# A streaming encoder layer on eight cores: rows loaded alone, shared row statistics, reordered first tiles and gates, and a triangular solve on half the columns

## The chip, the cores and the metric

The kernel runs on the 8 cores of one Trainium2 chip. Every core has the same program, its own share of the output rows, and reads all weights itself. The metric is the device time of the slowest core in microseconds; the time before is the median of three runs. Each core has TensorE (PE, with its weight loads shown as PEld), VectorE (DVE), ScalarE (ACT), GpSimd (POOL) and SyncE (SP); each works off its own queue in order, and semaphores tie the queues together. Here SP issues the weight transfers, and POOL the small loads and the stores.

## The reference

One layer of a hybrid encoder for 256 prompt rows and 8 streams of 16 rows. All is float32, D_MODEL is 2048.

```python
xp, xs = layer_norm(x_prompt, ...), layer_norm(x_sample, ...)     # entry norm
proj = h @ w_in_l                       # fq fk fv, forget gates, gq gk gv, two GDN gates, gz
fo = rms_norm(softmax(q k^T * HEAD_DIM**-0.5 + c_q - c_k, masked) v)       # 8 FoX heads
# 8 gated-DeltaNet heads: conv of width 4, silu, l2 norm, then the delta rule
ia = where(strict, (k b) k^T * decay, 0) + eye
u = triangular_solve(ia, v b);  w = triangular_solve(ia, k b exp(gcum))
out = concatenate([fo, go]) @ w_out
x = layer_norm(ALPHA * x + out);  x = layer_norm(ALPHA * x + swiglu(x))
```

Outputs are y for both groups, the new keys, values and log gates, the DeltaNet states and the last rows ahead of the convolution.

## The kernel before, in words

A core computes keys and values for all 256 prompt rows and its own stream's 16 (272 columns, KV), and everything else for its own 48 rows (plus 3 halo rows and one of padding: 52, OWN). x comes in three row tiles: 0 and 1 are 128 prompt rows each, 2 is the 52 own rows; 308 columns together.

**Weights.** All weights stream as pieces of 128 x 1024 (512 KB), in the order of PIECE_OF. A piece goes into a slot (`raw` has three; others open when regions come free, the ones in `over_xs` when the last key/value tile is done), ScalarE copies it to `w_hi` (`split_act`, L395), VectorE subtracts to get `w_lo` (`split_dve`, L402), and TensorE multiplies with both. Key/value tiles take two pieces each: `kv_piece` (L424) makes 8 x 3 products of 128 weight columns with 272 columns of `xs_hi`/`xs_lo`, the stationary copies of the normed rows. Blocks for own rows run in `own_piece` (L455). SP starts the transfer into a slot when VectorE has split what was there.

**Entry.** VectorE takes the row tiles in the order 2, 0, 1: statistics, a reciprocal root by small steps (`row_rsqrt`, `rsqrt`), and a scaling of the whole row. Then TensorE turns the 16 groups of 128 columns (`entry_pe`, L622, three transposes each, six banks). ScalarE takes the even groups (L678) and VectorE the odd ones (L664) through gain and bias; per four groups ScalarE makes `xs_hi` (L683) and VectorE `xs_lo` (L668), and each then splits one weight piece.

**Gates.** After piece 1 TensorE multiplies the gate weights (`gates_pe`, L632), VectorE copies the result out (L694, L695), TensorE turns it (L637), and `gates_dve` and `gates_act` work out the log gates. `sums_pe` (L741) then makes running sums, `sums_dve` (L759) copies them.

**Ticks.** The rest of the mixer hangs on ticks, `tick_at(g)`: every second piece each engine does the mixer's step of that tick behind the piece. One tick holds a key head's convolution (`conv_dve`, `tanh_act`, `silu_dve`) and the turn of an earlier head (`kturn_pe`).

**Solve.** The unit lower triangle is inverted by doubling, levels 1 to 6 (`LEVELS` is 7), for 16 blocks of 128 x 128 and, up to level 3, a block of the stream: `az_pe` (L990) multiplies A with U, `az_dve` (L997) masks into Z, `uz_pe` (L1006) multiplies with T, `uz_dve` (L1014) subtracts from U and turns U into T (L1017, by VectorE up to level 4); ahead of level 6 TensorE and ScalarE turn T (L1026, L1031).

Of the kernel before, what the change touches and what calls it, by code (L numbers as in the profile page):

```python
# [24 lines left out]
ALU = mybir.AluOpType  # L25
# [47 lines left out]
            for i in range(KD // UNITS if tile else (KD if n < B_DOWN else KF) // KPP)]  # L73
PIECES = len(PIECE_OF)
# [69 lines left out]
G_GATES = 1  # L144
# [4 lines left out]
for _name, _width in (("id", P), ("lp", P), ("up", P), ("ls", P), ("us", P), ("lv", LEVELS * P),  # L149
                      ("strict", 2 * P), ("strict_s", P), ("head", H), ("ms", NQ), ("own", 2 * NQ), ("mt", 2 * NQ),  # L150
                      ("mneg", NQ), ("hneg", H), ("sm", NQ), ("fold", 96), ("fm", KV + P), ("halo", 1)):
    LAYOUT[_name] = (NC, _width)
    NC += _width


def constants(core):
# [18 lines left out]
    for n in range(LEVELS):  # L175
        s = 1 << n
        below = (row // (2 * s) == col // (2 * s)) & (row // s % 2 == 1) & (col // s % 2 == 0)
        levels.append(below if n == 0 else below.T)
# [23 lines left out]
def encoder_layer(nc, d):  # L202
# [11 lines left out]
    with top:  # L214
# [105 lines left out]
        Z = carve(region_z, 0, 2 * H + 1, P)  # L320
        A10T = carve(region_z, 0, H, P)
# [13 lines left out]
        row_stats, row_mean, row_rstd = carve(region_vn, 0, 3, 4, 6), carve(region_vn, 72, 3, 2), carve(region_vn, 78, 3, 3)  # L335
# [16 lines left out]
        lv = [const("lv", slice(n * P, (n + 1) * P)) for n in range(LEVELS)]  # L352
# [142 lines left out]
        def weights_sp(sp):  # L495
# [118 lines left out]
        def entry_pe(pe):  # L614

            pe.wait_ge(sem("ident_in"), 16)
            pe.wait_ge(sem("rows_scaled"), 3)
            for k in range(KD):
# [5 lines left out]
                last.then_inc(sem("rows_turned"), 1)  # L624

# [14 lines left out]
        def row_rsqrt(dve, t):  # L640

            n = ROWS[t]
            y, x, tmp = (row_rstd[0:n, t, j:j + 1] for j in range(3))
            dve_link(dve, nc.vector.tensor_scalar(x, row_mean[0:n, t, 1:2], 1e-5, None, ALU.add))
            rsqrt(dve, y, x, tmp)

        def entry_dve(dve):
            V = nc.vector
            V.memset(cv, 0.0)
            for t in X_ORDER:  # L650
# [5 lines left out]
                dve_link(dve, V.bn_aggr(row_mean[0:n, t, :], row_stats[0:n, t].rearrange("p j s -> p (j s)")))  # L656
                row_rsqrt(dve, t)
                V.tensor_scalar(x_rows[t], x_rows[t], row_mean[0:n, t, 0:1], row_rstd[0:n, t, 0:1], ALU.subtract, ALU.mult)\
                    .then_inc(sem("rows_scaled"), 1)
            dve.wait_ge(sem("vecs_in"), 16)  # L660
            for q in range(4):
# [7 lines left out]
                split_dve(dve, q)  # L669
# [3 lines left out]
        def entry_act(act):  # L673
            act.wait_ge(sem("vecs_in"), 16)
            for q in range(4):
# [8 lines left out]
                split_act(act, q)  # L684
# [4 lines left out]
        def gates_dve(dve):  # L689
# [3 lines left out]
            dve.wait_ge(sem("gates_ps"), 1)  # L693
            V.tensor_copy(gate_rows[:, 0:PROMPT], bank[4][0:48, 0:PROMPT])  # L694
            V.tensor_copy(tiles(gate_rows[:, PROMPT:], H), bank[4][0:48, PROMPT:KV].unsqueeze(1).broadcast_to([48, H, NS]))\  # L695
                .then_inc(sem("gate_rows"), 1)
# [8 lines left out]
                                   op1=ALU.max).then_inc(sem("mag"), 1)  # L705
            dve.wait_ge(sem("lnmag"), 1)
# [17 lines left out]
            dve_link(dve, V.tensor_reduce(beta[:, 2, 0:1], beta_s, AX, ALU.add))  # L724

# [255 lines left out]

        def az_pe(pe, n):
# [3 lines left out]
            for g, at in groups(n):  # L986
                if n > 1:
                    pe.wait_ge(sem("u_ready"), before_level(n - 1) + g + 1)
                for m, j in enumerate(range(at.start, at.stop)):
                    last = nc.tensor.matmul(bank[2 + g][:, m * P:(m + 1) * P], a_tile(j), U[:, j, :], start=True, stop=True)  # L990
                last.then_inc(sem("z_ps"), 1)

        def az_dve(dve, n):
            for g, at in groups(n):
                dve.wait_ge(sem("z_ps"), before_level(n) + g + 1)
                m = at.stop - at.start
                nc.vector.tensor_tensor(Z[:, at, :], tiles(bank[2 + g][:, 0:m * P], m),  # L997
                                        lv[n].unsqueeze(1).broadcast_to([P, m, P]), ALU.mult).then_inc(sem("z_ready"), 1)

        def uz_pe(pe, n):  # L1000
            if n == LEVELS - 1:
                pe.wait_ge(sem("t_copied"), H // 2)
            for g, at in groups(n):
                pe.wait_ge(sem("z_ready"), before_level(n) + g + 1)
                for m, j in enumerate(range(at.start, at.stop)):
                    last = nc.tensor.matmul(bank[2 + g][:, m * P:(m + 1) * P], T[:, j, :], Z[:, j, :], start=True, stop=True)  # L1006
# [13 lines left out]
        def t_turn_pe(pe, g):  # L1020
# [554 lines left out]
        with nc.Block() as block:  # L1575
# [15 lines left out]
            def _(pe):  # L1591
# [56 lines left out]
            def _(act):  # L1648
# [28 lines left out]
                for g in range(PIECES):  # L1677
# [23 lines left out]
            def _(dve):  # L1701
# [14 lines left out]
                def tick(t):  # L1716
                    if t < FKT:
                        conv_dve(dve, t)
                    if t in steps:
# [6 lines left out]
                    if t < FKT:  # L1726
                        silu_dve(dve, t)
# [108 lines left out]
```

## Time and profile before

| | us |
|---|---|
| median of 3 runs | 889.64 (888.32 to 891.05) |
| profiled execution | 889.59 |
| its span, slowest core | 887.8 (cores 881.0 to 887.8) |
| TensorE busy | 765.0 |
| VectorE busy | 679.8 |
| ScalarE busy | 502.2 |

Times in the rows are microseconds from the start of the span. A busy TensorE is not TensorE at its peak, since products are pipelined. The chain of waits follows the work that ended last back to the start, and names at each step what was waited for.

### The profile page before, as it was taken

The numbers are of one execution on the slowest core, as the hardware profiler recorded it, in microseconds if no ns is written. First come the engines' busy times: TensorE is split into PE (matmuls) and PEld (weight loads), VectorE is DVE, ScalarE is ACT, GpSimd is POOL, SyncE is SP. The second block draws the span as 40 slices with busy tenths as digits, with TensorE's granted clock in tenths as the row PEclk, the third lists the DMA queues.
The fourth block names the chain that finished last, engine by engine and source line by source line (L and its number), as shares of the span: only waits on it lengthen the run. The fifth ranks groups of instructions, "written<-read, shape, count | busy, mean of one in ns | idle before, by whom it ended". The sixth has DMA issues, their size and how long they took to land.

```text
span 887.8 us, 11214 instructions; the slowest of 8 cores (881.0 to 887.8 us)
## 1 busy us (share of the span) xinstructions
PE 765.0 (86%) x4226; PEld 616.0 (69%) x4226; DVE 679.8 (77%) x933; ACT 502.2 (57%) x694; POOL 37.3 (4%) x61
## 2 busy tenths in 40 slices
PE   0889999999998998989886999888888798787875
PEld 0579999999988997867665666655455565455543
DVE  6667788876895437574898999987788787777776
ACT  0545554442334345445675788876676676666662
POOL 1030010100000003200000000000000000000000
PEclk9989999999999999899898899999999998997998
DMA  8224544453554445997999999999999999999991
GB/s 261 90 92 143 177 147 142 136 183 110 190 159 138 140 144 169 329 326 272 307 336 347 311 337 347 321 342 346 325 344 342 326 344 340 325 347 341 330 354 45
DMA packets 48279, 224.27 MB, mean 253 GB/s; under 512 B 5725, under 2 KB 6525, under 8 KB 35629
## 3 DMA queue, kind: packets, MB, share of 16 engines
q1 hardware_dynamic: 46721, 218.51, 73.6%
q0 software_dynamic: 1504, 5.04, 1.8%
q8 instruction: 33, 0.54, 0.2%
q14 instruction: 21, 0.17, 0.1%
HBM read 219.78 MB, written 3.76 MB: 252 GB/s over the span
## 4 chain that ended last, share of the span: by engine, by line
PE 40%; DMA 32%; DVE 23%; ACT 4%; issue 2%; SPq 0%; ACTq 0%; DVEq 0%
PE bank L424 22%; DVE w_lo L402 15%; DMA region_ext<-in_w 11%; DMA region_vn<-in_w 9%; DMA region_x<-in_w 6%; PE bank L455 5%; ACT w_hi L395 3%; DMA raw<-in_w 3%; DMA over_xs<-in_w 2%; PE bank L622 2%; PE bank L990 1%; PE bank L1006 1%; DVE region_t L1017 1%; DVE region_x L1014 1%; DVE region_vn L654 1%
## 5 line engine op out<-in xcount | busy, mean ns | idle before, releaser
L402 DVE TENSOR_TENSOR w_lo<-raw,w_hi 128x1024 fp32r<-128x1024 f32 x134 | 161.6, 1225 | 98.4 <-ACT w_hi L395 97.9
L455 PE MATMUL bank<-w_hi,xst 128*128 128x512 f32 x448 | 199.3, 445 | 32.1 <-DVE w_lo L402 26.6
L395 ACT ACTIVATE w_hi<-raw 128x1024 fp32r<-128x1024 f32 x134 | 139.3, 1053 | 128.2 <-PE bank L424 68.6
L424 PE MATMUL bank<-xs,w_hi 128*128 128x272 f32 x1024 | 202.8, 297 | 0.6 <-ACT region_x L1565 0.6
L455 PE MATMUL bank<-w_lo,xst 128*128 128x512 f32 x448 | 183.6, 410 | 0.0
L424 PEld LDWEIGHTS bank<-xs,w_hi 128*128 128x128 f32 x1024 | 165.1, 193 | 1.5 <-ACT region_x L1565 0.8
L455 PEld LDWEIGHTS bank<-w_hi,xst 128*128 128x128 f32 x448 | 88.5, 198 | 91.9 <-DVE w_lo L402 60.6
L424 PE MATMUL bank<-xs,w_lo 128*128 128x272 f32 x512 | 150.2, 293 | 0.0
L455 PE MATMUL bank<-w_hi,xs 128*128 128x512 f32 x240 | 108.2, 451 | 23.4 <-DVE w_lo L402 21.4
L455 PE MATMUL bank<-w_lo,xs 128*128 128x512 f32 x240 | 100.3, 418 | 0.0
L424 PEld LDWEIGHTS bank<-xs,w_lo 128*128 128x128 f32 x512 | 98.5, 192 | 0.0
L455 PEld LDWEIGHTS bank<-w_lo,xst 128*128 128x128 f32 x448 | 88.9, 199 | 13.5
L455 PEld LDWEIGHTS bank<-w_hi,xs 128*128 128x128 f32 x240 | 48.7, 203 | 57.5 <-DVE w_lo L402 29.0
L402 DVE TENSOR_TENSOR w_lo<-region_ext,w_hi 128x1024 fp32r<-128x1024 f32 x56 | 66.2, 1221 | 10.4 <-ACT w_hi L395 10.0
L402 DVE TENSOR_TENSOR w_lo<-over_xs,w_hi 128x1024 fp32r<-128x1024 f32 x48 | 57.4, 1223 | 16.1 <-ACT w_hi L395 15.9
L395 ACT ACTIVATE w_hi<-region_ext 128x1024 fp32r<-128x1024 f32 x56 | 56.5, 1050 | 20.1 <-DMA region_ext<-in_w 17.9
L395 ACT ACTIVATE w_hi<-over_xs 128x1024 fp32r<-128x1024 f32 x48 | 49.2, 1052 | 22.2 <-DMA over_xs<-in_w 12.2
L455 PEld LDWEIGHTS bank<-w_lo,xs 128*128 128x128 f32 x240 | 49.0, 204 | 7.9
L402 DVE TENSOR_TENSOR w_lo<-region_t,w_hi 128x1024 fp32r<-128x1024 f32 x30 | 35.9, 1221 | 9.5 <-ACT w_hi L395 9.2
L480 PEld LDWEIGHTS bank<-cn,region_a 128*128 128x128 f32 x272 | 36.6, 199 | 7.7 <-ACT region_a L474 5.4
L402 DVE TENSOR_TENSOR w_lo<-region_vn,w_hi 128x1024 fp32r<-128x1024 f32 x28 | 33.5, 1221 | 9.5 <-ACT w_hi L395 9.1
L480 PE MATMUL bank<-cn,region_a 128*128 128x96 f32 x272 | 37.2, 282 | 2.2 <-ACT region_a L474 2.0
(353 smaller groups left out, 989.5 us busy)
## 6 DMA issues: line engine op xcount, KB each, us to landing
raw<-in_w SPq DMA_DIRECT2D x104, 512.0 KB, 4.2
region_ext<-in_w SPq DMA_DIRECT2D x28, 1024.0 KB, 23.8
over_xs<-in_w SPq DMA_DIRECT2D x30, 512.0 KB, 17.9
raw<-in_w SPq DMA_DIRECT2D x15, 1024.0 KB, 21.9
region_t<-in_w SPq DMA_DIRECT2D x15, 1024.0 KB, 22.8
region_vn<-in_w SPq DMA_DIRECT2D x14, 1024.0 KB, 26.0
region_x<-in_w SPq DMA_DIRECT2D x13, 1024.0 KB, 27.2
over_xs<-in_w SPq DMA_DIRECT2D x9, 1024.0 KB, 14.8
```

The source lines that it names most:

```text
L395: nc.scalar.activation(w_hi[:, g % SPLIT, :], slots[SLOT[g]], ACT.Copy).then_inc(sem("w_high"), 1)
L402: nc.vector.tensor_tensor(w_lo[:, g % SPLIT, :], slots[SLOT[g]], w_hi[:, g % SPLIT, :], ALU.subtract)\
L424: last = nc.tensor.matmul(bank[tile % 2][:, 0:KV], w[:, g % SPLIT, c], x[:, k, :], start=(k == 0 and j == 0), stop=(k == KD - 1 and j == 2))
L455: last = nc.tensor.matmul(bank[b % 2][:, :], rows[:, k, :], w[:, g % SPLIT, c], start=(k == 0 and w is w_hi), stop=(g == LAST_PIECE[b] and ...
L480: last = nc.tensor.matmul(bank[b % 2][:, i * 96:(i + 1) * 96], ev(b)[:, i * P:(i + 1) * P], const("fold"), start=True, stop=True)
L622: last = nc.tensor.transpose(bank[2 + k % ENTRY_BANKS][:, t * P:t * P + n], x_rows[t][:, k * P:(k + 1) * P], ident[0:n, 0:n])
L654: last = V.bn_stats(row_stats[0:n, t, j, :], x_rows[t][:, j * CW:(j + 1) * CW])
L990: last = nc.tensor.matmul(bank[2 + g][:, m * P:(m + 1) * P], a_tile(j), U[:, j, :], start=True, stop=True)
L1006: last = nc.tensor.matmul(bank[2 + g][:, m * P:(m + 1) * P], T[:, j, :], Z[:, j, :], start=True, stop=True)
L1014: ins = V.tensor_tensor(U[:, at, :], U[:, at, :], tiles(bank[2 + g][:, 0:m * P], m), ALU.subtract)
L1017: ins = V.transpose(T[:, at, :], U[:, at, :])
```

## The change

It does these things:
- The three row tiles load ahead of everything else: SP waits for tile 0 before it issues weights, POOL waits for tile 1 before its seven small loads. The gate weights and the other constants go out one piece later.
- ScalarE takes the statistics of row tile 2 (two passes with accumulation), VectorE those of 0 and 1; one reciprocal root serves all three. Scaling goes by quarters of 512 columns, tiles 0 and 1 on VectorE, tile 2 on ScalarE; TensorE waits by quarter. Splits 0 and 1 come ahead of the loop, where quarters 2 and 3 of the scaling take their places.
- TensorE multiplies ones 72 times before its first transpose. Twelve groups are turned before piece 0, four behind it.
- Pieces 1 and 2 change places: the first halves of tiles 0 and 1, then their second halves.
- Gates come after piece 2, their rows are copied out by ScalarE; VectorE's part is in two, around the silu of tick 0. Ticks 0 and 1 come with pieces 2 and 3, on TensorE tick 1 with piece 4.
- In level n of the solve only the columns of U whose bit n is set are computed: 64 of 128. Level 6 also uses 64 of the rows and weight columns, and its mask becomes a copy.

```diff
+PIECE_OF[1], PIECE_OF[2] = PIECE_OF[2], PIECE_OF[1]
-G_GATES = 1
+PE_LATE = 4
+G_GATES = 2
+WARM_UP = 72
...
             sp.dma_start(vecs[:], d["vecs"]).then_inc(sem("vecs_in"), 16)
+            sp.wait_ge(sem("x_in0"), 16)
             for g, unit, before in TRANSFERS:
-                if g == 2:
+                if g == 3:
...
             nc.gpsimd.memset(ones, 1.0).then_inc(sem("ones_set"), 1)
+            pool.wait_ge(sem("x_in1"), 16)
...
+        def turn_rows_pe(pe, tiles_of_k):
+            for k in tiles_of_k:
+                if k % 4 == 0:
+                    pe.wait_ge(sem("rows_scaled_dve"), k // 4 + 1)
+                    pe.wait_ge(sem("rows_scaled_act"), k // 4 + 1)
...
+        def entry_pe(pe):
+            pe.wait_ge(sem("ones_set"), 1)
+            for n in range(WARM_UP):
+                nc.tensor.matmul(bank[0][:, 0:P], ones, ones, start=True, stop=True)
+            pe.wait_ge(sem("ident_in"), 16)
+            turn_rows_pe(pe, range(0, 12))
...
         def entry_dve(dve):
...
+            dve_link(dve, last)
+            dve.wait_ge(sem("row_sums"), 1)
+            dve_link(dve, V.tensor_scalar(row_mean[0:OWN, 2, :], row_part[0:OWN, 1:3], 1.0 / D, None, ALU.mult))
+            y, x, tmp, shift = (row_rstd[:, j, :] for j in range(4))
+            dve_link(dve, V.tensor_scalar(x, row_mean[:, :, 1], 1e-5, None, ALU.add))
+            rsqrt(dve, y, x, tmp)
+            V.scalar_tensor_tensor(out=shift, in0=row_mean[:, :, 0], scalar=-1.0, in1=y, op0=ALU.mult, op1=ALU.mult)\
+                .then_inc(sem("row_rstd"), 1)
+            scale_rows_dve(dve, 0)
+            scale_rows_dve(dve, 1)
             dve.wait_ge(sem("vecs_in"), 16)
+            split_dve(dve, 0)
+            split_dve(dve, 1)
             for q in range(4):
...
-                split_dve(dve, q)
+                if q < 2:
+                    scale_rows_dve(dve, q + 2)
+                else:
+                    split_dve(dve, q)
...
         def entry_act(act):
+            act.wait_ge(sem("x_in2"), 16)
+            shift, total, square = (row_part[0:OWN, j:j + 1] for j in range(3))
+            act_link(act, nc.scalar.activation(row_junk, x_rows[2], ACT.Copy, accum_out=total))
+            act_link(act, nc.scalar.activation(shift, total, ACT.Copy, scale=-1.0 / D))
+            nc.scalar.activation(row_junk, x_rows[2], ACT.Square, bias=shift, accum_out=square).then_inc(sem("row_sums"), 1)
+            split_act(act, 0)
+            split_act(act, 1)
+            act.wait_ge(sem("row_rstd"), 1)
+            scale_rows_act(act, 0)
+            scale_rows_act(act, 1)
...
+        def gate_rows_act(act):
+            act.wait_ge(sem("gates_ps"), 1)
+            nc.scalar.activation(gate_rows[:, 0:PROMPT], bank[4][0:48, 0:PROMPT], ACT.Copy)
+            nc.scalar.activation(tiles(gate_rows[:, PROMPT:], H), bank[4][0:48, PROMPT:KV].unsqueeze(1).broadcast_to([48, H, NS]),
+                                 ACT.Copy).then_inc(sem("gate_rows"), 1)
...
         def az_pe(pe, n):
-                    last = nc.tensor.matmul(bank[2 + g][:, m * P:(m + 1) * P], a_tile(j), U[:, j, :], start=True, stop=True)
+                    last = nc.tensor.matmul(bank[2 + g][reach(n), m * HALF:(m + 1) * HALF], a_tile(j)[:, reach(n)], odd(U[:, j, :], n),
+                                            start=True, stop=True)
...
         def uz_dve(dve, n):
-                ins = V.tensor_tensor(U[:, at, :], U[:, at, :], tiles(bank[2 + g][:, 0:m * P], m), ALU.subtract)
+                to = odd(U[reach(n), at, :].rearrange("p j c -> p (j c)"), n)
+                ins = V.tensor_tensor(to, to, bank[2 + g][reach(n), 0:m * HALF].rearrange("p (b c) -> p b c", c=1 << n), ALU.subtract)
...
+        def pe_tick_at(g):
+            return {PE_LATE - 1: None, PE_LATE: tick_at(PE_LATE - 1)}.get(g, tick_at(g))
         def tick_at(g):
+            if g < 4:
+                return g - 2 if g >= 2 else None
...
                     kv_piece(pe, g) if PIECE_OF[g][0] else own_piece(pe, g)
+                    if g == 0:
+                        turn_rows_pe(pe, range(12, KD))
```

`odd(x, n)` takes, of every 2 x 2^n columns, the upper 2^n; `reach(n)` is the lower 64 at level 6 and all 128 below it. `scale_rows_dve` and `scale_rows_act` scale one quarter.

## Rows read from the trace of the kernel before

**Rows 1.** Windows: start:end, length, busy (count) per engine, clock, DMA share, GB/s.

```profile
282.00:347.00 65.00, 64.36 (x506) 62.23 (x505) 31.57 (x45) 25.78 (x46) 3.78 (x7) 1.00 0.43 136
430.00:870.00 440.00, 371.68 (x1451) 255.96 (x1452) 373.47 (x391) 314.97 (x347) 4.77 (x5) 0.93 0.99 334
```

**Rows 2.** The chain of waits, longest pieces in order of time: start, length, what.

```profile
24.83 14.34 PE bank L622 x48
...
65.28 1.91 PE bank L741 x18
...
73.72 6.06 PE bank L424 x48
...
195.69 3.79 PE bank L990 x34
...
350.08 16.76 DMA over_xs<-in_w
```

**Rows 3.** The timeline of the entry, POOL and VectorE: start, length, instruction, count.

```profile
0.74 0.20 POOL L536 MEMSET ones<- 128x128 f32 x1 [0.29 <-POOLq L1830]
...
18.81 2.46 DVE L654 BATCH_NORM_STATS2 region_vn<-region_ext 128x6 f32<-128x512 f32 x4
...
23.34 1.34 DVE L658 TENSOR_SCALAR region_ext<-region_ext,region_vn 128x2048 f32<-128x2048 f32 x1
```

**Rows 4.** Landing of row tiles 0 and 1, and of the first weight pieces.

```profile
DMA to landing us min/median/max: 8.8/11.1/13.5
...
raw<-in_w SPq DMA_DIRECT2D x2, 512.0 KB, 15.8
```

**Rows 5.** The timeline of one round of the entry's loop, VectorE.

```profile
32.67 1.10 DVE L664 TENSOR_SCALAR region_x<-bank,vecs 128x308 f32<-128x308 f32 x2
...
35.01 1.29 DVE L668 TENSOR_TENSOR xs<-region_x,xs 128x1088 fp32r<-128x1088 f32 x1 [1.24 <-ACT xs L683]
...
36.22 1.22 DVE L402 TENSOR_TENSOR w_lo<-raw,w_hi 128x1024 fp32r<-128x1024 f32 x1
...
37.35 1.10 DVE L664 TENSOR_SCALAR region_x<-bank,vecs 128x308 f32<-128x308 f32 x2
```

**Rows 6.** Windows: the first stretches of key products behind the transposes and behind the gates.

```profile
39.10:44.40 5.30, 5.30 (x24) 5.30 (x24) 3.48 (x5) 3.68 (x6) 0.32 (x3) 1.00 0.39 129
...
56.10:61.40 5.30, 5.24 (x24) 5.15 (x25) 2.36 (x16) 3.27 (x5) 0.08 (x1) 0.50 0.00 0
```

**Rows 7.** The timeline of TensorE where the clock is 0.50, around 357 us.

```profile
355.28 1.86 PE L1181 MATMUL bank<-region_vn,kc 128*128 128x96 f32 x8 [3.69 <-DVE region_vn L1165]
357.08 1.44 PE L1185 MATMUL bank<-ones,region_x 128*48 128x1 f32 x16
```

**Rows 8.** The timeline of gates and sums.

```profile
47.95 4.18 PE L632 MATMUL bank<-xs,xst 128*48 128x272 f32 x32
...
55.83 0.27 DVE L695 COPY region_z<-bank 48x128 f32<-48x128 f32 x1
...
56.75 0.23 DVE L699 TENSOR_TENSOR dec<-bank,gbias 128x72 f32<-128x72 f32 x1 [0.65 <-PE bank L637]
...
60.84 0.22 ACT L732 ACTIVATE beta<-dec 128x24 f32<-128x24 f32 x1
...
69.51 0.48 DVE L759 COPY sums<-bank 128x16 f32<-128x16 f32 x5
...
72.24 0.43 DVE L840 SCALAR_TENSOR_TENSOR kc<-region_cv 128x256 f32<-128x256 f32 x1 [1.97 <-ACT region_cv L831]
```

**Rows 9.** The instructions of line 741, the ones with one moving column.

```profile
L741 PE MATMUL bank<-gsum,cn x4: 229/250/250, 65.5 to 66.3; 128*128 128x1 f32 x4
```

**Rows 10.** Groups by line and shape, 180 to 292 us: busy, mean ns | idle before.

```profile
L990 PEld LDWEIGHTS bank<-region_x,region_a 128*128 128x128 f32 x198 | 23.2, 191 | 2.6 <-DVE region_t L1017 2.3
...
L1014 DVE TENSOR_TENSOR region_x<-region_x,bank 128x512 f32<-128x512 f32 x24 | 15.5, 665 | 0.0
...
L1031 ACT ACTIVATE region_t<-bank 128x512 f32<-128x512 f32 x4 | 2.4, 597 | 4.9 <-PE bank L1026 4.9
```

More of the change, by code:

```diff
@@ L143 @@
 ENTRY_BANKS = 6
-G_GATES = 1
+PE_LATE = 4
+G_GATES = 2
+WARM_UP = 72
 LAYOUT = {}
 NC = 0
-for _name, _width in (("id", P), ("lp", P), ("up", P), ("ls", P), ("us", P), ("lv", LEVELS * P),
+for _name, _width in (("id", P), ("lp", P), ("up", P), ("ls", P), ("us", P), ("lv", P + (LEVELS - 2) * HALF),
                       ("strict", 2 * P), ("strict_s", P), ("head", H), ("ms", NQ), ("own", 2 * NQ), ("mt", 2 * NQ),
@@ L174, in constants @@
     levels = []
-    for n in range(LEVELS):
+    for n in range(LEVELS - 1):
         s = 1 << n
         below = (row // (2 * s) == col // (2 * s)) & (row // s % 2 == 1) & (col // s % 2 == 0)
-        levels.append(below if n == 0 else below.T)
+        levels.append(below if n == 0 else below.T[:, i // s % 2 == 1])
     put("lv", np.concatenate(levels, 1))
@@ L351, in encoder_layer @@
         ident = const("id")
-        lv = [const("lv", slice(n * P, (n + 1) * P)) for n in range(LEVELS)]
+        lv = [const("lv", slice(0, P))] + [const("lv", slice(P + n * HALF, P + (n + 1) * HALF)) for n in range(LEVELS - 2)]
         G = sums[:, 0:2 * H + 1]
@@ L638, in gates_pe, with scale_rows_dve, scale_rows_act @@
             last.then_inc(sem("gates_ps"), 1)
[L640 to L645, printed above, removed]
+        def scale_rows_dve(dve, q):
+            for t in (0, 1):
+                n, c = ROWS[t], slice(q * CW, (q + 1) * CW)
+                last = nc.vector.tensor_scalar(x_rows[t][:, c], x_rows[t][:, c], row_mean[0:n, t, 0:1], row_rstd[0:n, 0, t:t + 1],
+                                               ALU.subtract, ALU.mult)
+            last.then_inc(sem("rows_scaled_dve"), 1)
+        def scale_rows_act(act, q):
+            c = slice(q * CW, (q + 1) * CW)
+            nc.scalar.activation(x_rows[2][:, c], x_rows[2][:, c], ACT.Identity, scale=row_rstd[0:OWN, 0, 2:3],
+                                 bias=row_rstd[0:OWN, 3, 2:3])\
+                .then_inc(sem("rows_scaled_act"), 1)
         def entry_dve(dve):
@@ L649, in entry_dve @@
             V.memset(cv, 0.0)
-            for t in X_ORDER:
+            dve_link(dve, V.memset(row_mean, 1.0))
+            for t in (0, 1):
                 n = ROWS[t]
@@ L980, in before_level, with odd, reach, halves @@
             return sum(NGROUP[1:n])
+        def odd(x, n):
+            return x.rearrange("p (b e c) -> p b e c", e=2, c=1 << n)[:, :, 1, :]
+        def reach(n):
+            return slice(0, HALF if n == LEVELS - 1 else P)
+        def halves(b, m):
+            return tiles(bank[b][:, 0:m * HALF], m)
         def az_pe(pe, n):
@@ L1005, in uz_pe @@
                 for m, j in enumerate(range(at.start, at.stop)):
-                    last = nc.tensor.matmul(bank[2 + g][:, m * P:(m + 1) * P], T[:, j, :], Z[:, j, :], start=True, stop=True)
+                    last = nc.tensor.matmul(bank[2 + g][reach(n), m * HALF:(m + 1) * HALF], T[reach(n), j, reach(n)],
+                                            Zc[reach(n), j, :], start=True, stop=True)
                 last.then_inc(sem("uz_ps"), 1)
@@ L1025, in t_turn_pe @@
             for m in range(4):
-                last = nc.tensor.transpose(bank[6][:, m * P:(m + 1) * P], U[:, 4 * g + m, :], ident)
+                last = nc.tensor.transpose(bank[6][0:HALF, m * HALF:(m + 1) * HALF], U[0:HALF, 4 * g + m, 0:HALF],
+                                           ident[0:HALF, 0:HALF])
             last.then_inc(sem("t_turned"), 1)
```

47 lines of the change are left out of this document (26 added, 21 removed).

## The prediction

> **What bounds the kernel now.** I read the windows first: from 430 to 870 us the DMA engines are 99% busy at 334 GB/s; from 282 to 347 us they are 43% busy, and TensorE is busy for 64.36 of 65 us [rows 1]. So there is a first part that compute sets and a second that the weight stream sets. The chain of waits, in order of time, shows the joint: at 350.08 it passes into a DMA into over_xs, the memory that the stationary rows of x hold until the last key/value tile is done [rows 2]. Only then does the stream get more than three slots. Nothing behind the joint is tied to a time of day: what the first part gains or loses, the end does too, one to one. The change lies wholly ahead of the joint, in two places: the entry (up to piece 6, which starts at 73.72 in the chain) and the triangular solve (from 195.69 on) [rows 2]. Between them the order of work is as before.
>
> The profiled execution took 889.59 us (span 887.8 and 1.8 around it), the median is 889.64; the sum is made against 889.6.
>
> **The entry, step by step.** Before: one row tile at a time gets its statistics (2.46 us of bn_stats, 2.07 of small steps until the scaling at 23.34, 1.34 us for scaling 2048 columns) [rows 3], three times over; then transposes from 24.83 for 14.34 us, 0.298 us each [rows 2].
>
> After, DMA: x0 and x1 landed 8.8 and 13.5 us after their issue, at 10.5 and 15.6, beside weights and POOL's loads; w1 landed 15.8 us after its own, at about 20 [rows 4]. Alone, 2.6 MB of identity and rows take 7.8 us at 334 GB/s [rows 1]: x1 lands between 9.5 and 15.6; I take 11.5 (nearer to the rate, since nothing competes). SP's queue stands until x0 is there, so weights go out from about 8.5 instead of 3; w1 lands between 12 and 20, I take 17.5. POOL's seven loads, queued behind x1, have no reader before about 44; were this cover gone, they would cost what they are late.
>
> After, statistics: bn_stats of x1 end at 14.0; one chain of small steps for all rows is 2.07 plus two more of 0.2, to 16.5. Four scalings of a quarter are 4 x (1.34/4 + 0.06) = 1.6, to 18.1. Splits 0 and 1 stand ahead of the loop now, 1.22 each [rows 5]: 20.5. ScalarE's share (two passes of 2048 columns for tile 2, at 0.60 per 512 [rows 10] some 2.4 each, a table load, the two splits) is ready in time if w1 lands at 17.5; at 20 everything comes 1.5 later.
>
> After, ones: an fp32 product is two instructions (17 products stand as x34 [rows 2]), so 72 are 144. The ones are set at 0.94 [rows 3]. What does one cost? At the 0.50 clock (1.2 GHz) 24 products of a key piece take 5.3 us; from 39.1 on 24 take 5.3 us as well, though the column reads 1.00 there: I go by the pace, which is that of the low level [rows 6]. In both places it rose some 5.5 us after the first product. At the low level an instruction with 128 weight columns costs 0.225 (eight from 355.28 to 357.08 [rows 7]), at the full one 0.1115 (3.79/34 [rows 2]). With 5.5 us at the low level that is 24 instructions, then 120 x 0.1115 = 13.4: the ones end at 20.0. The data is ready at 20.5, so it hides them.
>
> Then the loop: VectorE's first xn comes at 21.0. From xn (32.67) to the end of xs_lo (36.30) it took 3.63, and the period is 4.68 [rows 5]; in two rounds a split of 1.22 gives way to 0.8 of scaling. So xs_ready comes at 24.6, 29.0, 33.4 and 38.3; split 3 and the gate weights (0.55) end at 40.1. On TensorE transposes of k = 11 wait for xn 5, at 26.0; piece 0 runs from 26.4 at the low level, after waits and transposes, for 5.45 us: 31.9. Here I choose: the clock rises there, as it did twice after 5.5 us. Four last groups 1.3: 33.2. Piece 1, now the first half of tile 1, is 3.03 (6.06/2 [rows 2]): 36.2. Piece 2 ends 1.5 behind xs_ready 4: 39.8. Gates are 4.18 [rows 8]: from 40.1 to 44.3. ScalarE carries the gate rows out in two copies, at most 0.8: 45.1; before, TensorE stood from 52.1 until VectorE's copy at 55.83 [rows 8]. Transposes 0.5, piece 3: 48.7; piece 4: 51.7; sums 1.91 [rows 2] and a key turn: 53.9; piece 5: 56.9.
>
> What is late next: on ScalarE the gates' exponential, logarithm and tanh stand ahead of split 7. From VectorE's first gate step to the end of that tanh it was 4.3 us (56.75 to 61.06 [rows 8]); VectorE is free of conv 0 at 47.1, so 51.4. Split 7 on both engines: 53.7; conv 1, 2.0: 55.7; from the copies of sums to the silu 3.2 (69.51 to 72.7 [rows 8]): 59.0. The turn of key 1, queued on TensorE behind piece 5, waits for this silu for 2.1 us. Piece 6 starts at 59.2 instead of 73.72: **14.5 us**. If the clock stays low through piece 1, groups cost 3.6 and the piece 5.45; gates end at 48.1, piece 5 at 60.5, the silu comes at 61.3: 12.3 us.
>
> **The solve.** Levels 1 to 6 multiply 64 moving columns instead of 128, but up to level 5 the weights stay 128 columns wide. What counts is in the trace: 18 products of 1 to 56 moving columns took 1.91 us, 0.106 each [rows 2], and some of them have one column [rows 9]; that is the pace of 128. So levels 1 to 5 give TensorE nothing. With 48 weight columns and one moving column, 16 took 1.44 us at the low level, 0.09 against 0.225 [rows 7]: the cost follows the weight columns. Level 6 has 64: 0.09 x 64/48 / 2 = 0.06 at the full level, so its 64 instructions save 64 x 0.0515 = 3.3 us. T's four turns alternate four transposes (0.45, to 0.23) with a copy of 0.60 [rows 10] that becomes about 0.37: 4 x 0.45 = 1.8. On VectorE 512 columns are 0.665 [rows 10]; 256 I put at 0.39 for both the mask of Z and the update of U. In levels 1 and 2 TensorE is the bound and this hides; from level 3 on TensorE waited 2.3 us for VectorE's groups in all [rows 10], of which I take 1.5. Bounds of this term: 0, if runs of 2 to 32 columns cost VectorE double (the trace has none in this form), and 2.3. Sum **6.6 us**, between 5.1 and 7.4.
>
> The Trainium skill, "TensorE: Matmul & The Clock Gate", section Back-to-back issue gap, gives the gap of an isolated product as its moving columns over the clock, plus 2.5 ns. By it the solve would halve on TensorE at every level; the pace of the one-column products here speaks against it. It is the rival of halved products below.
>
> **Sum.** 889.6 - 14.5 - 6.6 = **868.5 us**; with the clock low for one piece more, 870.7.
>
> **Rivals.**
> - Ones at the low level throughout: 144 x 0.225 = 32.4, first transpose at 33.5. For it: the pace was still low behind 14.34 us of transposes [rows 2, 6]. Against: behind products of weights it rose twice. VectorE's loop starts up to 14.3 later and the entry gains 0.2: 882.8.
> - Halved products: 0.06 for 64 moving columns at every level. Levels 1 and 2 save 136 x 0.0515 = 7.0, levels 3 to 5 some 0.5 each before VectorE is the bound: 860. Against: [rows 9].
> - The solve gives nothing (short runs cost VectorE so much that it eats level 6): 875.
> - Slower: narrow products let the clock fall in the solve. The 332 instructions of levels 1 to 5 go from 0.1115 to 0.225, 37.7 us more; less 21.1, that is 906. It decides from 21.1/37.7 = 56% of them at the low level. For it: the clock is low around short work at 357 [rows 7]. Against: that followed a wait, 1.91 us of narrow sums held the full pace, and each 3.8 us of levels 1 and 2 is followed by 6 us of wide products [rows 2].
> - The rows don't come sooner (x1 at 15.6): VectorE's chain shifts by 4.1, 872.6.
>
> **How the numbers follow.** The forecast, 868.5: 0.45; clock late, 870.7: 0.27; rows late 0.06; nothing from the solve 0.05; ones low 0.07; halved products 0.05; slower 0.03; an end within 0.3% (what a measurement can tell from no change) 0.02. The likeliest case alone: 864 to 873. The range 860 to 878 leaves out ones low, slower, and the lower half of halved products. Faster 0.95, same 0.02, slower 0.03.
>
> **What will show it.** Ones at two paces, the first transpose at 20 to 21; piece 0 near 26, gates near 40; a wait of TensorE for a silu, then piece 6 near 59; products of levels 1 to 5 still at 0.11, of level 6 at 0.06; the DMA into over_xs about 21 us sooner, and the same distance from there to the end. The forecast is wrong if that distance changes, if the ones end behind 25, or if piece 6 starts outside 56 to 63.

## The result, and the profile after

The changed kernel takes 0.9902 of the time before, 95% interval 0.9885 to 0.9919: 880.7 us against 889.4, so 8.7 us faster. Two more comparisons gave 0.9876 (0.9854 to 0.9898) and 0.9886 (0.9866 to 0.9906), 11.0 and 10.2 us. The forecast was 868.5, 21.1 us faster, with a range from 860 to 878: it was wrong, and the gain is about half of it. In 18 of the first 20 executions of the changed kernel the records of some cores show a lower granted clock (0.81 from 70.6 to 231.0 us on core 0 of the profiled one), so that the median of all 20 is 895.0 us against 889.4 before; the ratios and the table are read without it (the ratios but for one execution of the third comparison and three of e14_late_all), and no ratio is read of e8_all, e11_pipe_turn and e12_best, where no execution was free of it. Here the core is 6, the one shown of before (span 887.8, now 873.3).

The chain of waits of the changed kernel, core 6 (start, length, what), answers [rows 2]; L429 is the product of a key/value piece (424 before), L1058 the first product of a solve level (990 before):

```profile
31.16 5.63 PE bank L429 x24
...
66.22 6.05 PE bank L429 x48
...
188.16 3.74 PE bank L1058 x34
...
267.87 6.25 PE bank L429 x48
```

The windows of the same core answer [rows 1]: first part on TensorE, second on the DMA engines, as before.

```profile
268.00:333.00 65.00, 64.36 (x505) 62.22 (x505) 31.77 (x47) 25.80 (x46) 3.79 (x7) 1.00 0.44 145
430.00:855.00 425.00, 353.05 (x1402) 239.54 (x1402) 359.59 (x370) 304.40 (x334) 4.78 (x5) 0.96 0.99 335
```

The joint, in the view of one tile (over_xs: issues, length, first and last start), of the kernel before and of the changed one, core 6:

```profile
L511 SPq DMA_DIRECT2D over_xs<-in_w x39: 327/640/3294, 347.4 to 834.5; - x39
```

```profile
L517 SPq DMA_DIRECT2D over_xs<-in_w x39: 327/577/3886, 334.1 to 819.3; - x39
```

The first of these loads is issued 13.3 us sooner on this core, and from there to the end it is 540.4 and 539.2 us. Both numbers can be read for every core, and the start of level 1 of the solve too. Their means over the cores (all in us) split each kernel into an entry (with the key and value tiles behind it), a stretch from the solve to the joint, and the stretch behind it, which depends on DMA and differs by some us from one execution to the next:

| kernel (cores read) | level 1 starts | to first load into over_xs | from there to the end | ratio, 95% |
|---|---|---|---|---|
| before (8) | 192.6 | 152.4 | 540.4 | 1 |
| changed (6) | 186.7 | 146.5 | 539.7 | 0.9902 (0.9885-0.9919) |
| changed, second comparison (8) | 186.5 | 146.8 | 542.8 | 0.9876 (0.9854-0.9898) |
| changed, third (6) | 186.6 | 147.2 | 540.8 | 0.9886 (0.9866-0.9906) |
| e3_entry_only (8) | 187.1 | 152.3 | 545.1 | 0.9940 (0.9924-0.9955) |
| e4_solve_only (8) | 192.4 | 147.2 | 543.8 | 0.9922 (0.9908-0.9935) |
| e2_ones0 (8) | 186.9 | 146.2 | 543.7 | 0.9886 (0.9871-0.9901) |
| e1_pipe (8) | 183.6 | 147.2 | 543.4 | 0.9842 (0.9822-0.9862) |
| e15_pipe_again (6) | 183.0 | 146.9 | 541.5 | 0.9847 (0.9823-0.9872) |
| e9_pipe_ones0 (8) | 186.1 | 145.8 | 540.4 | 0.9876 (0.9859-0.9892) |
| e5_gates (8) | 188.0 | 147.7 | 542.9 | 0.9908 (0.9893-0.9923) |
| e10_gates2 (8) | 185.2 | 146.9 | 540.8 | 0.9875 (0.9861-0.9890) |
| e6_turn (8) | 187.1 | 143.3 | 542.9 | 0.9857 (0.9837-0.9877) |
| e14_late_all (8) | 190.4 | 143.4 | 542.0 | 0.9918 (0.9887-0.9948) |
| e13_all_ones0 (8) | 191.0 | 143.2 | 541.5 | 0.9890 (0.9875-0.9905) |
| e17_late_gates_turn (8) | 185.3 | 143.2 | 542.2 | 0.9819 (0.9801-0.9836) |
| e18_noones_gates_turn (8) | 186.4 | 143.3 | 543.0 | 0.9837 (0.9818-0.9856) |

So the solve gave 5.2 to 5.9 us of the 6.6 forecast, and the entry 5.9 to 6.1 of 14.5. The entry is where most of the forecast gain was lost. In the solve, core 6, level 1 takes 3.74 us for 34 instructions (above, 3.79 before), and level 6, with 64 weight columns, 2.08 for 32:

```profile
257.13 2.08 PE L1058 MATMUL bank<-region_x,region_a 128*64 128x64 f32 x32
```

The waits of TensorE, core 6, 18 to 180 us (who waited for whom: us, times, longest) name two places:

```profile
PE bank L630 <- DVE region_ext L660: 2.5, 2, 2.2
PE bank L798 <- DVE region_vn L770: 2.0, 1, 2.0
PE bank L653 <- ACT region_z L780: 0.6, 1, 0.6
PE bank L912 <- DVE ks L899: 0.4, 1, 0.4
```

L630 is a transpose of the rows, waiting for a scaling (L660); L798 a product of the sums, waiting for the logs of the gates (L770). VectorE's timeline shows two reasons why the scaling is late: the statistics of row tile 1 (L679) wait for its load until 13.74, where the forecast took 11.5, and the scaling of the third quarter stands behind the first xs_lo (L702).

```profile
13.74 2.47 DVE L679 BATCH_NORM_STATS2 region_vn<-region_ext 128x6 f32<-128x512 f32 x4 [0.73 <-DMA region_ext<-in_x]
...
25.25 1.29 DVE L702 TENSOR_TENSOR xs<-region_x,xs 128x1088 fp32r<-128x1088 f32 x1 [1.24 <-ACT xs L731]
26.46 1.00 DVE L660 TENSOR_SCALAR region_ext<-region_ext,region_vn 128x512 f32<-128x512 f32 x2
27.38 1.10 DVE L698 TENSOR_SCALAR region_x<-bank,vecs 128x308 f32<-128x308 f32 x2
```

How the clock goes is in these windows (the granted clock is the column ahead of the last two): the ones at their faster pace, most of the first eight groups of transposes, the four groups behind the wait, piece 0, the last four groups.

```profile
7.50:19.80 12.30, 12.12 (x109) 11.93 (x107) 8.38 (x24) 6.82 (x9) 3.85 (x7) 1.00 1.00 300
19.80:24.40 4.60, 4.48 (x22) 2.57 (x22) 4.22 (x7) 2.17 (x4) 0.00 (x0) 0.83 0.87 221
27.50:31.10 3.60, 3.59 (x13) 1.89 (x13) 2.36 (x4) 2.53 (x4) 0.00 (x0) 0.50 0.16 66
31.10:36.60 5.50, 5.50 (x25) 5.50 (x25) 4.26 (x6) 2.34 (x3) 0.00 (x0) 0.51 0.01 3
36.60:38.80 2.20, 2.20 (x14) 1.32 (x12) 0.60 (x1) 1.04 (x2) 0.00 (x0) 1.00 0.50 177
```

The ones bring TensorE to 0.111 us an instruction (12.12/109). On this core the clock falls to 0.50, 1.2 of 2.4 GHz, at 22.9 us, inside the first eight groups and 2.4 us ahead of the wait; a gap of 0.30 us stands between ones and transposes here. Core 5 is like it (22.7 us, behind a gap of 0.93). On the other six cores the clock falls only in the wait or just behind it (25.4 to 27.4 us). Core 7, its first eight groups and the four behind the wait:

```profile
19.50:24.10 4.60, 4.60 (x27) 2.75 (x25) 3.58 (x5) 2.67 (x4) 0.00 (x0) 1.00 0.90 282
26.60:30.10 3.50, 3.50 (x12) 1.84 (x12) 2.26 (x4) 2.47 (x4) 0.00 (x0) 0.51 0.13 52
```

The low clock holds through the four groups on all eight cores, and through half or all of piece 0 (until 33.5 to 36.5 us).

### The profile page after: what moved, and what is told of

Same layout as the page of the kernel before. It is cut to its first block, busy times and chain, and to the rows that moved or that the text cites. A ratio compares the mean times of both kernels' runs of the same rounds, so it can differ in the third digit from the quotient of the medians.

```text
span 890.7 us, 11501 instructions; the slowest of 8 cores (869.0 to 890.7 us)
## 1 busy us (share of the span) xinstructions
PE 784.7 (88%) x4370; PEld 639.4 (72%) x4370; DVE 661.6 (74%) x916; ACT 510.0 (57%) x705; POOL 35.1 (4%) x61
## 4 chain that ended last, share of the span: by engine, by line
PE 42%; DMA 34%; DVE 19%; ACT 3%; issue 2%; SPq 0%; ACTq 0%; DVEq 0%
PE bank L429 22%; DMA region_vn<-in_w 18%; DVE w_lo L407 14%; DMA region_x<-in_w 10%; PE bank L460 6%; DMA region_ext<-in_w 3%; PE bank L1058 2%; PE bank L1079 2%; ACT w_hi L400 2%; DMA over_xs<-in_w 2%; DMA region_ext<-in_x 1%; PE bank L1503 1%; PE bank L630 1%; PE bank L1305 1%; PE bank L485 1%
## 5 line engine op out<-in xcount | busy, mean ns | idle before, releaser
L460 PE MATMUL bank<-w_hi,xst 128*128 128x512 f32 x448 | 198.4, 443 | 36.5 <-DVE w_lo L407 31.0
L429 PE MATMUL bank<-xs,w_hi 128*128 128x272 f32 x1024 | 214.1, 309 | 0.6 <-ACT region_x L1647 0.6
L429 PEld LDWEIGHTS bank<-xs,w_hi 128*128 128x128 f32 x1024 | 177.5, 210 | 1.8 <-ACT region_x L1647 0.8
L429 PE MATMUL bank<-xs,w_lo 128*128 128x272 f32 x512 | 155.9, 304 | 0.0
L460 PE MATMUL bank<-w_hi,xs 128*128 128x512 f32 x240 | 105.8, 441 | 27.2 <-DVE w_lo L407 23.8
L429 PEld LDWEIGHTS bank<-xs,w_lo 128*128 128x128 f32 x512 | 107.1, 209 | 0.0
L460 PEld LDWEIGHTS bank<-w_lo,xst 128*128 128x128 f32 x448 | 88.6, 198 | 13.3
L460 PE MATMUL bank<-w_lo,xs 128*128 128x512 f32 x240 | 97.3, 405 | 0.0
L460 PEld LDWEIGHTS bank<-w_hi,xs 128*128 128x128 f32 x240 | 46.8, 195 | 63.5 <-DVE w_lo L407 31.0
L407 DVE TENSOR_TENSOR w_lo<-region_ext,w_hi 128x1024 fp32r<-128x1024 f32 x56 | 66.2, 1222 | 9.7 <-ACT w_hi L400 9.5
L460 PEld LDWEIGHTS bank<-w_lo,xs 128*128 128x128 f32 x240 | 47.0, 196 | 7.1
L407 DVE TENSOR_TENSOR w_lo<-region_vn,w_hi 128x1024 fp32r<-128x1024 f32 x28 | 33.5, 1222 | 12.0 <-ACT w_hi L400 11.8
L400 ACT ACTIVATE w_hi<-region_vn 128x1024 fp32r<-128x1024 f32 x28 | 28.4, 1051 | 17.6 <-DMA region_vn<-in_w 14.3
## 6 DMA issues: line engine op xcount, KB each, us to landing
region_t<-in_w SPq DMA_DIRECT2D x15, 1024.0 KB, 22.7
```

The costliest lines, as they stand in the source:

```text
L400: nc.scalar.activation(w_hi[:, g % SPLIT, :], slots[SLOT[g]], ACT.Copy).then_inc(sem("w_high"), 1)
L407: nc.vector.tensor_tensor(w_lo[:, g % SPLIT, :], slots[SLOT[g]], w_hi[:, g % SPLIT, :], ALU.subtract)\
L429: last = nc.tensor.matmul(bank[tile % 2][:, 0:KV], w[:, g % SPLIT, c], x[:, k, :], start=(k == 0 and j == 0), stop=(k == KD - 1 and j == 2))
L460: last = nc.tensor.matmul(bank[b % 2][:, :], rows[:, k, :], w[:, g % SPLIT, c], start=(k == 0 and w is w_hi), stop=(g == LAST_PIECE[b] and ...
```

## The experiments

**One half at a time.** e3_entry_only puts the old solve back, e4_solve_only puts the new one into the kernel before:

```
-    matmul(bank[2 + g][reach(n), m * HALF:(m + 1) * HALF], a_tile(j)[:, reach(n)], odd(U[:, j, :], n), ...)
+    matmul(bank[2 + g][:, m * P:(m + 1) * P], a_tile(j), U[:, j, :], ...)
...
```

> The changed kernel with the solve of the kernel before (whole columns in levels 1 to 6 and in the turns of T). Theory (the solve gave 6 to 7 us on an undisturbed core, some of which the slowest core loses to a clock that falls at its end): mean of the cores' spans 6 us above that of the changed kernel, slowest core 3 to 6 us above: 884 to 887. Rival (the solve gives nothing): within 1 us of the changed kernel, 880 to 882.

> The kernel before with the half-column solve alone. Theory: 6 us off the mean of the cores' spans, and on the slowest core 2 to 6 us, 883 to 887. Rival (the solve gives nothing, or the wait for the weights takes it back): 888 to 890.

Entry alone: level 1 5.5 us sooner, nothing behind it. Solve alone: the stretch behind level 1 5.2 shorter, nothing ahead. Ratios 0.9940 and 0.9922 add up to 1.4% against 1.0 to 1.2% for both. On the chip of this group the kernel before took 895.7 us, so the times expected, which start from 889, are read as ratios. The rival (nothing from the solve) falls.

**The order of the entry.** e1_pipe:

```
-    scale 0, 1; split 0, 1; each quarter q: xn(q), xs_lo(q), scale q+2 or split q
+    VectorE: scale 0..2, xn 0, scale 3, xn 1, split 0, low 0, xn 2, low 1, split 1, xn 3, low 2, low 3, split 2, 3
+    ScalarE: scale 0..2, xn 0, scale 3, xn 1, high 0, xn 2, high 1, xn 3, high 2, high 3, split 2, 3
-    turn_rows_pe(pe, range(0, 12)) ... piece 0 ... turn_rows_pe(pe, range(12, KD))
+    turn_rows_pe(pe, range(0, KD)) ahead of piece 0
```

> The changed kernel with another order on VectorE and ScalarE ahead of the pieces: three quarters of the rows are scaled before the first normalised tile, the fourth behind the first two; the normalised tiles of quarter q+1 are made ahead of the split of quarter q; all sixteen groups of transposes stand ahead of piece 0. Theory (the entry lost its gain to the third quarter's scaling, which stood behind the first split of a quarter, and to a loop of 4.46 us a quarter): transposes end near 28 instead of 31.1 and 38.8 us, the last xs_ready near 35 instead of 41.5, gates end near 44 instead of 49.1, the whole 4 to 5 us faster than the changed kernel: 875 to 877 us. Rival (the weight stream gives an earlier entry back): gates earlier all the same, time within 1 us of the changed kernel, 880 to 882 us.

> e1_pipe again, beside the changed kernel on one chip. Theory: 3 to 4 us below the changed kernel where the clock holds across the gap between the ones and the first transposes. Rival: within 1 us of it.

> The changed kernel again, for e15_pipe_again: ratio to the kernel before 0.987 to 0.990 by the two comparisons so far.

Level 1 starts at 183.6 and 183.0 instead of 186.6, 3.0 to 3.6 us sooner, short of the 4 to 5 expected first; the points of the ratios (0.9847 beside 0.9886 on one chip) are 3.5 us apart, their intervals overlap. On e1_pipe's core 6 sixteen groups and two pieces run at full clock, and the gates end at 43.5 instead of 49.1:

```profile
20.00:29.00 9.00, 8.99 (x49) 5.38 (x49) 8.06 (x14) 8.29 (x14) 0.00 (x0) 1.00 0.58 211
29.00:35.30 6.30, 6.25 (x49) 6.03 (x48) 6.25 (x7) 4.43 (x7) 3.96 (x4) 1.00 0.30 88
```

On its core 5 the same windows hold 35 and 24 instructions:

```profile
20.00:29.00 9.00, 8.97 (x35) 4.89 (x35) 7.11 (x12) 6.33 (x10) 0.00 (x0) 0.63 0.66 194
29.00:35.30 6.30, 6.30 (x24) 4.39 (x24) 5.86 (x8) 4.91 (x7) 0.65 (x3) 0.50 0.45 135
```

There the first transposes came 0.66 us after the last product of ones, and the clock fell; it fell so on three of the eight cores (gaps of 0.64 to 0.69), and held on five (gaps of 0.21 to 0.64).

**The ones.** e2_ones0 and e9_pipe_ones0 take them out of the changed kernel and of e1_pipe:

```
-WARM_UP = 72
+WARM_UP = 0
```

> The changed kernel without the 72 products of ones. Theory (the clock that they raised fell again while PE waited 3.1 us for the third quarter's scaling, so that only the first eight groups of transposes gained): first eight groups about 1 us slower, the ninth still waits for the scaling, piece 0 starts within 1 us of 31.1 and still takes 5.5 us: time within 1 us of the changed kernel (880 to 882). Rival (they carry the entry's gain, as the prediction had it): piece 0 later by 3 us or more, 884 us or more.

> e1_pipe without the 72 products of ones. Theory (the ones are worth their clock where no wait follows them): the sixteen groups of transposes take 14.3 us instead of 9.0 and the first piece part of its low pace, gates 5 to 7 us later than in e1_pipe, time at or above that of the changed kernel. Rival (e2_ones0 told the whole of it, the ones give nothing): within 1 us of e1_pipe.

In the changed kernel the ones are worth 0.4 us (186.9 against 186.5), in e1_pipe 2.5 to 3.1 (186.1 against 183.6 and 183.0). In these runs they pay where the clock doesn't fall before the pieces begin.

**The gates.** e5_gates and e10_gates2; the first moves VectorE's steps and GpSimd's copy of the own rows, the second VectorE's and ScalarE's steps and leaves GpSimd's work:

```
 (both)        gates_dve(dve) ahead of conv_dve(dve, 0), was behind it
 (e5_gates)    pool.wait_ge(sem("gl_ready"), 1) ahead of the xst work, was sem("gates_ps")
 (e10_gates2)  gate_logs_dve ahead of silu_dve(dve, 0); gates_act ahead of ScalarE's tick(0)
```

> The changed kernel with the gates' VectorE steps ahead of the first convolution instead of behind it, and with GpSimd's tiles of the own rows (xst) built behind the logs of the gates instead of beside the convolution. Theory (the sums wait 2.1 us for the gates because the gates' VectorE steps stand behind a convolution that took 3.26 us beside GpSimd's work instead of 1.6): the wait ahead of the sums goes, the clock does not fall there, piece 5 takes 3.1 us instead of 4.6, first matmul of level 1 about 3 us sooner, time 3 us below the changed kernel. Rival (silu of the first tile, now behind the gates, becomes the wait at the turn of key 1): the sums start 2 us sooner and the turn of key 1 starts at the same time, gain under 0.5 us.

> The changed kernel with the gates' steps ahead of the first convolution on VectorE and ahead of the tanh of the first tile on ScalarE, the logs between convolution and silu, and GpSimd's xst where it was. Theory (what e5_gates lost again was the second convolution beside GpSimd's moved work, 2.06 us instead of 0.36 for its first step, and the silu that stood behind the sums): sums wait under 0.7 us, turn of key 1 waits under 0.7 us, level 1 starts 2 to 3 us sooner than in the changed kernel, time 2 to 3 us below it. Rival (the convolution beside GpSimd's work delays the logs as much as before): sums wait as before, gain under 0.5 us.

e5_gates gained nothing: its rival held. GpSimd's work met the second convolution in place of the first. Its timelines, GpSimd and VectorE, core 6:

```profile
56.52 2.81 POOL L563 TENSOR_TENSOR xst<-region_x,xst 128x832 fp32r<-128x832 f32 x1
...
57.44 2.06 DVE L876 TENSOR_SCALAR region_cv<-region_ext,cw 128x275 f32<-128x275 f32 x1
59.53 1.59 DVE L878 SCALAR_TENSOR_TENSOR region_cv<-region_ext,cw,region_cv 128x275 f32<-128x275 f32 x3
```

Apart from GpSimd's tensor_tensor, L876 takes 0.35. In the changed kernel it was the first convolution that ran beside it (core 6, GpSimd and VectorE); the three steps of L878 take 1.59 in e5_gates:

```profile
50.80 1.98 POOL L563 TENSOR_TENSOR xst<-region_x,xst 128x832 fp32r<-128x832 f32 x1
50.91 3.26 DVE L878 SCALAR_TENSOR_TENSOR region_cv<-region_ext,cw,region_cv 128x275 f32<-128x275 f32 x3
```

The turn of key 1 then waited 2.2 us for silu in e5_gates. e10_gates2 removed the wait of the sums and kept that of 2.2 us at key 1; level 1 starts 1.3 us sooner than in the changed kernel (185.2), below the 2 to 3 expected. A ratio of 0.9875 beside 0.9876 to 0.9902 doesn't show it by itself.

**The turns of T.** e6_turn:

```
-    if g >= 1: pe.wait_ge(sem("t_copied"), g)
+    if g >= 2: pe.wait_ge(sem("t_copied"), g - 1)
-    transpose(bank[6][0:HALF, ...
+    transpose(bank[6 + g % 2][0:HALF, ...
```

> The changed kernel with the turns of T ahead of level 6 in two banks in turn, so that TensorE need not wait for ScalarE's copy before the next round. Theory (the four rounds of 0.94 us are TensorE waiting for the copy, and this wait lowers the clock on most cores): the four rounds take 2.4 us instead of 3.8, the clock does not fall behind them, first load into over_xs 1.4 us sooner on all cores and up to 5 us on those whose clock fell, time 1.5 to 4 us below the changed kernel. Rival (the rounds are ScalarE's copies one behind another, 0.5 us each with their hand-over): gain under 0.7 us and the clock falls as before.

> The changed kernel itself once more, beside the three kernels of this group, so that they are compared on one chip. Theory (the time is the issue of the first load into over_xs plus a stretch bound by the DMA queues, which is the same for both kernels): the gain is the 12 us by which that load is issued sooner, ratio to the kernel before 0.985 to 0.989. Rival (the slowest core loses some of it, as the first comparison had it): 0.989 to 0.992.

The timelines of TensorE, changed kernel (second comparison) and e6_turn, both core 0:

```profile
257.18 0.41 PE L1101 MATMUL bank<-cn,region_x 64*64 64x64 f32 x4
258.14 0.38 PE L1101 MATMUL bank<-cn,region_x 64*64 64x64 f32 x4 [0.56 <-ACT region_t L1107]
259.08 0.38 PE L1101 MATMUL bank<-cn,region_x 64*64 64x64 f32 x4 [0.56 <-ACT region_t L1107]
260.02 0.38 PE L1101 MATMUL bank<-cn,region_x 64*64 64x64 f32 x4 [0.56 <-ACT region_t L1107]
```

```profile
256.97 0.64 PE L1101 MATMUL bank<-cn,region_x 64*64 64x64 f32 x8
257.94 0.65 PE L1101 MATMUL bank<-cn,region_x 64*64 64x64 f32 x8 [0.34 <-ACT region_t L1107]
```

Four rounds took 3.2 us and take 1.6. These are the windows behind them, first the changed kernel, then e6_turn:

```profile
260.00:272.00 12.00, 11.97 (x68) 10.78 (x69) 3.77 (x6) 2.98 (x4) 0.00 (x0) 0.57 0.37 129
```

```profile
260.00:272.00 12.00, 12.00 (x113) 11.56 (x112) 6.92 (x10) 4.42 (x5) 0.00 (x0) 1.00 0.52 165
```

In the changed kernel six of eight cores read 0.57 or 0.86 there, in e6_turn all eight 1.00. The stretch is 143.3 us instead of 146.8. The two cores of the changed kernel that read 1.00 (3 and 6) have 144.6, so that 1.3 of the 3.5 us are the waits, and the other 2.2 the clock of the six.

**Together.** e8_all joins e1_pipe, e5_gates and e6_turn; e11_pipe_turn e1_pipe and e6_turn; e12_best e1_pipe, e10_gates2 and e6_turn.

> The orders of e1_pipe, e5_gates and e6_turn together. Theory (they remove three separate waits of TensorE ahead of the stretch bound by the DMA queues): 5 + 2 + 1.5 us, first load into over_xs near 324 us, ratio to the kernel before 0.974 to 0.980. Rival (the weights of the first pieces arrive too late for an entry that early): no more than e1_pipe gave, 0.982 to 0.985.

> The orders of e1_pipe and e6_turn together. Theory (two separate stretches): first load into over_xs near 328 us, 4 to 5 us below the changed kernel by the first and 2 by the second, ratio to the kernel before 0.978 to 0.983. Rival (the later stretch gives the entry's gain back): no better than e6_turn, 0.985.

> The orders of e1_pipe, e10_gates2 and e6_turn together. Theory: first load into over_xs near 325 us, ratio to the kernel before 0.974 to 0.980. Rival (weights of the pieces arrive too late): as e11_pipe_turn.

Their ratios (0.9962, 0.9960, 0.9939) are not read, for the reason given with the result, and e8_all and e11_pipe_turn tell nothing more here. On e12_best's core 2 the clock, once up, reads 1.00 until 280 us; this core starts piece 6 at 58.1, level 1 at 179.8 and the first load into over_xs at 323.2. Its waits of TensorE:

```profile
PE bank L928 <- DVE ks L915: 2.2, 1, 2.2
PE bank L429 <- DVE w_lo L407: 1.0, 1, 1.0
PE bank L653 <- ACT region_z L796: 0.6, 1, 0.6
```

With three orders that the changed kernel doesn't have, this core shows the entry that was forecast: the clock held, no wait at the sums, 2.2 us at silu, piece 6 in the forecast's 56 to 63. Its load is 21.9 us ahead of the mean before, in other parts than forecast: 12.8 by the entry, and 9.0 behind it, with the turns in two banks.

e13_all_ones0 and e14_late_all take the joined orders without ones, and on the changed kernel's own entry, and both move tanh_act(act, t) on ScalarE from behind sums and key turns to ahead of them:

> The orders of e1_pipe, e10_gates2 and e6_turn together, ScalarE's tanh of a tile ahead of the sums' exponentials, and no products of ones. Theory (each wait removed gives its length; without the ones the transposes run at the low pace, 14.3 us instead of 9): level 1 starts near 182 us, first load into over_xs near 326, ratio to the kernel before 0.979 to 0.983. Rival (the entry is as late as in e9_pipe_ones0 and what follows gives nothing): 0.987.

> The changed kernel with its own entry and products of ones, and with the orders of e10_gates2 and e6_turn and the tanh ahead of the exponentials. Theory: level 1 starts near 183 us (two waits of 2.1 us gone), first load into over_xs near 327, ratio 0.979 to 0.984. Rival (only the turns of T count): 0.985 to 0.988.

Level 1 started later, at 191.0 and 190.4. The tanh waits for VectorE's convolution, and now the key turns' copies queue behind it. The waits of TensorE, e14_late_all, core 6, 60 to 180 us:

```profile
PE bank L912 <- DVE ks L899: 2.2, 6, 1.0
PE bank L980 <- DVE gks L944: 2.0, 1, 2.0
PE bank L956 <- ACT region_x L928: 0.9, 1, 0.9
```

The one wait of 2.2 us at key 1, and 0.4 at L980 (e10_gates2, core 6), became eight waits of 5.1 us in all. e17_late_gates_turn is e14_late_all, and e18_noones_gates_turn e13_all_ones0, with the tanh alone put back:

> e14_late_all with ScalarE's tanh back behind the exponentials: the changed kernel with the orders of e10_gates2 and e6_turn. Theory (the reorder of the tanh cost 5 us on TensorE between 66 and 180 us): level 1 starts near 185 us, first load into over_xs near 329.5, ratio to the kernel before 0.981 to 0.985. Rival (the gates' order and the turns give nothing when joined): 0.988 to 0.992 as e14_late_all.

> e13_all_ones0 with the tanh back behind the exponentials: the orders of e1_pipe, e10_gates2 and e6_turn without products of ones. Theory: level 1 starts near 185.5 us, first load into over_xs near 329, ratio 0.981 to 0.985. Rival (as e13_all_ones0): 0.988 to 0.990.

Both came as the theory had it, and the tanh is shown to be the cause. e17_late_gates_turn is the fastest kernel measured, 0.9819, 874.7 us beside 891.1 before, and beats the changed kernel in each of its comparisons.

## Why the prediction was wrong

- **Where the bound lies: right.** The end moved with the joint; the distance behind it stayed within some us (540.4, then 539.7 to 542.8).
- **Ones, first transposes: right on core 6.** The ones run at two paces and end at 19.6, the first transpose starts at 19.9. But that rows and ones meet is chance: on e1_pipe's eight cores the gap went from 0.21 to 0.69 us, and the sum had none.
- **The step that failed: "On TensorE transposes of k = 11 wait for xn 5, at 26.0; piece 0 runs from 26.4".** The sum counted the third scaling in the length of VectorE's rounds and never as something that transposes 8 to 11 wait for. It ended at 27.46, the groups ran at the low pace to 31.1, and piece 0 was 4.7 us late. Gates began at 44.96 instead of 40.1.
- **What the 4.7 us are made of.** Redone with its own times, the sum has the third scaling end at 25.4 (0.8 behind the xs_ready of 24.6) and four groups at 0.33 each end at 26.7, only 0.3 late. Of the rest, 2.1 is that VectorE's whole chain was late, and 2.3 that the groups took 3.6 us instead of 1.3. The first comes from row tile 1, which landed at 13.7, between the 11.5 of the forecast and the 15.6 of its rival of late rows; SP had its first weights on the way from 10.15. The second is the clock, which the sum had at full for these groups, and a transpose that was priced too low: the last four groups, at full clock, took 2.2 and not 1.3. The forecast's branch of a late clock, with gates ending at 48.1, is nearer to the 49.1 measured. e1_pipe, which moves the scaling and all transposes ahead, starts level 1 3.0 to 3.6 us sooner in the mean though its rows landed at 12.9 to 14.0; on core 6, where the clock held, its gates end at 43.5. So order and clock together are shown to cost the gates' delay; what the late rows alone cost is not, as no run has them sooner.
- **"piece 4: 51.7; sums", without a wait: wrong.** The sums waited 2.0 us. The forecast had "VectorE is free of conv 0 at 47.1" and priced nothing for GpSimd beside it; the convolution's last three steps took 3.26 us instead of 1.6, and e10_gates2, with the gates' steps ahead of it, has no wait at the sums. The Trainium skill, "SBUF — State Buffer", section Who interferes with whom, says of a VectorE instruction with two SBUF inputs, or in a two-port mode, and a GpSimd one that reads SBUF, that the one issued second stands until the first is done. The trace agrees: e5_gates' L876 began inside GpSimd's tensor_tensor and ended at 59.50, 0.17 behind its end at 59.33.
- **The silu, 2.1 us: hidden behind the late sums.** With sums that late the wait for it shrank to 0.4; e10_gates2 and e12_best, with sums on time, show 2.2.
- **Piece 6 at 59.2: it came at 66.2 on core 6** (7.0 late), of which 4.8 is the gates and most of the rest the wait of the sums and a piece 5 that began at the low clock (4.6 us instead of 3.0), less 1.7 of silu.
- **The solve, 6.6: measured 5.2 to 5.9.** The parts were about right: 3.74 us for 34 instructions of 64 columns in level 1, no gain there; level 6 2.08 for 32, 0.065 each; a round of T's turns 0.94 instead of 1.41. What the sum lacked is the clock behind the turns, 2.2 us in the mean of a0_after's cores. Where it held (cores 3 and 7 of the first comparison) the stretch is 144.6, 7.4 less than the 152.0 of the six cores before whose clock held there. The rival of halved products falls: products with 64 moving columns are 0.11 us apart with 128 weight columns and 0.065 with 64. By the Trainium skill, "TensorE: Matmul & The Clock Gate", section Back-to-back issue gap, isolated products of 64 moving columns would be 29 ns apart, an estimate from its formula; the section adds that in a stream the weight loads set the spacing as well, and the trace agrees, as the 0.11 and 0.065 follow the weight columns.
- **Ones low throughout: it did not come.** That rival had the first transpose at 33.5; it came at 19.9. What they are worth is another number, which the forecast never gave: leaving them out cost 0.4 us in the changed kernel, as the entry loses that clock anyway, and 2.5 to 3.1 in e1_pipe.

What stays open: why a gap of 0.64 us let the clock fall on one core (1 of e1_pipe) and not on another (4), whether the gap of 0.30 is what let it fall on core 6 of the changed kernel, and what the entry would gain from rows that land sooner.

## What to carry to other kernels

A step put later to shorten one chain has to be checked against every engine that reads it: here a scaling of 1 us, queued behind a step that waits for another engine, held TensorE for 2 to 3 us, and on most cores the clock that 19 us of products had bought was lost there. Here work that only raises the clock was worth its place once the stretch behind it had no such wait, and hardly before. When a wait is removed by reordering a queue, the sum has to include the later rounds: e14_late_all won 2.2 us once and lost 5.1 in eight places.

## What the runs showed of the hardware

- Behind the three waits of 0.56 us between narrow transposes (64 columns), TensorE's clock fell to 0.50 on six of eight cores of the changed kernel; behind one of 0.34 it read 1.00 on all of e6_turn's. In the mean the fall cost more than the waits: 2.2 us against 1.3. The waits' length doesn't tell it alone: in the kernel before three waits of 0.78 stand there, between transposes of 128 columns, and the clock fell on two of eight cores.
- A tiny VectorE instruction can stand for as long as GpSimd's. The timelines of core 6 of e10_gates2; L750 takes 0.17 us in the changed kernel:

```profile
49.34 1.96 POOL L563 TENSOR_TENSOR xst<-region_x,xst 128x832 fp32r<-128x832 f32 x1
...
49.59 1.75 DVE L750 TENSOR_SCALAR dec<-dec 128x24 f32<-128x24 f32 x1
```

Both end at 51.3: the 24 columns waited.
